# Four low halves of weight units, made by GpSimd in place of VectorE

## The chip, the cores and the metric

The kernel runs on one core of a Trainium2 chip. The metric is the device time of one execution in microseconds. Three runs of the kernel before took 2886.98, 2891.97 and 2892.22 us, with 2891.97 as median.

## The reference

The input x has 512 tokens of 1024 features, all in fp32. Two blocks follow each other. The first has two layers, each of them a feed-forward part, a mixer and a second feed-forward part:

```
mod = (silu(c) @ ada_w[i] + ada_b[i]);  shift, scale, gate = mod split
h = rms_norm(x, g) * (1 + scale) + shift
x = x + 0.5 * gate * swiglu(h, w_in, w_out)      # feed-forward, hidden size 2816
h = rms_norm(x, g) * (1 + scale) + shift
x = x + gate * mixer(h)                          # layer 0: pooling, layer 1: gated convolution
h = ...;  x = x + 0.5 * gate * swiglu(h, w_in, w_out)
```

The second block is one layer of attention beside gated linear attention over 512 tokens and 256 context tokens, followed by an MLP. The change doesn't touch it.

## The kernel before

All activations lie with features on the partitions: `X` is 128 x 8 x 512, the tile k of eight holding features 128 k to 128 k + 127 of all 512 tokens. A matrix product in fp32 accuracy is made of three products of a shorter type, fp32r. Each operand is split in a high half, the rounded value, and a low half, the difference to it; `products` (L1666) adds high times high, low times high and high times low into one PSUM bank.

The weights are cut into *units* of 128 x 2048 (an output unit of a feed-forward part has 1408 columns), numbered in the order in which they are used. Unit u goes through these stations, with buffers `W_RAW`, `W_HI` and `W_LO` in two slots, u mod 2:

- SyncE's queue loads it into `W_RAW` (`unit`, L439), as soon as the low half of unit u − 2 is made and its raw buffer free.
- ScalarE rounds it into `W_HI` (`split_hi`, L576), when it has landed and TensorE is through with unit u − 2, and counts `hi_done`.
- VectorE subtracts the two into `W_LO` (`split_lo`, L967), and counts `lo_done`. This semaphore is one counter for all units; those that wait on it take a count of u + 1 to mean that unit u is ready. So the low halves have to be made in the order of the units.
- TensorE waits for `lo_done` of u + 1 and runs its products: 48 matmuls for a unit of a feed-forward input, six for each of the eight feature tiles k.

Each engine works through its own list of instructions in order and waits on semaphores. VectorE's and ScalarE's lists in a unit are: low half of the next unit, then the work on the products of this one.

Ahead of each part stands a norm, numbered r = 0 to 7. ScalarE squares the tiles of `X`, VectorE sums them, TensorE sums over partitions (`norm`, L1690) and spreads the inverse root over a bank. Then `norm_split` (L1102) makes the normed input h in eight tiles: VectorE multiplies (`normed`, L1096), ScalarE adds the shift and rounds to the high half (`h_hi`, L623), VectorE makes the low half (`lo`, L1105) and counts `h_ready`. The first unit's products wait for `h_ready` tile by tile: step k of the unit needs `lo(k)`. So TensorE starts on the unit when the first of eight tiles is there. The first unit's own high and low halves were made before the norm. Those of the second unit are made inside the norm for r = 2 to 5, where `ahead` names this unit: ScalarE's `split_hi` stands after its tile 3, VectorE's `split_lo` after `lo(4)` (L1119).

Norms 2, 3 and 5 stand ahead of the feed-forward parts f = 1, 2 and 3, norm 4 ahead of the convolution mixer. In a feed-forward part `in_unit` (L1135) makes the low half of the next unit, for a middle unit also three row products of the modulation weights (`ada`, L979), and then the gate product of its own unit, `GT`, split into `G_HI` and `G_LO`.

GpSimd issues the loads of the modulation weights, in groups g = 1 to 8 of eight pairs (`ada`, L545). The first pair of group g is loaded when the last of group g − 1 has been used, the others when VectorE has used the pair before. Groups 3, 5 and 7 belong to the first halves of the feed-forward parts 1, 2 and 3. Beyond that GpSimd sets a few constants and stores some tiles. It does no arithmetic.

Of the kernel before, what the change touches and what calls it, by code (L numbers as in the profile page):

```python
# [32 lines left out]
ALU = mybir.AluOpType  # L33
ACT = mybir.ActivationFunctionType
F32 = mybir.dt.float32
# [25 lines left out]
U_FFN = [0, FFN_UNITS + 1, 2 * FFN_UNITS + 1, 3 * FFN_UNITS + 1 + 16]  # L61
U_POOL = FFN_UNITS
U_CONV = 3 * FFN_UNITS + 1
# [98 lines left out]
def at(n):  # L162
    return At(n)
# [22 lines left out]
def build(nc, ins, out):  # L186
    ctx_ = ExitStack()
    with ctx_:
        def sb(name, shape, dt=F32):
            return ctx_.enter_context(nc.sbuf_tensor(name, shape, dt))  # L190
# [8 lines left out]
        W_RAW = [sb(f"w_raw{s}", [P, FULL]) for s in range(2)]  # L199
        W_BASE = nc.sbuf_base  # L200
        W_RAW_LO = [nc.alloc_sbuf_tensor_at(f"w_raw_lo{s}", [P, FULL], F32R, offset=W_BASE - (2 - s) * FULL * 4) for s in range(2)]
        W_HI = [sb(f"w_hi{s}", [P, FULL], F32R) for s in range(2)]
        W_LO = [sb(f"w_lo{s}", [P, FULL], F32R) for s in range(2)]
# [126 lines left out]
        hi_done = sem("hi_done")  # L330
        lo_done = sem("lo_done")
# [201 lines left out]
        @block.gpsimd  # L533
        def _(pool):
            nc.gpsimd.memset(ONES[:], 1.0).then_inc(const_ready, 1)
            nc.gpsimd.memset(ONES_D[:, 0:1], 1.0 / D)
            nc.gpsimd.memset(ONES_D[:, 1:2], 1.0 / DV)
            nc.gpsimd.memset(ONES_HD[:], 1.0 / HD).then_inc(const_ready, 1)
            nc.gpsimd.memset(EPS_C[:], EPS).then_inc(const_ready, 1)
            pool.wait_ge(first_used, 16)  # L540
            for n in range(2):
                pool.dma_start(COND[n + 1][:], ins["conds"][n + 1:n + 2, :].broadcast_to([P, D])).then_inc(cond_2_landed, 16)
            pool.dma_start(POOL[:], ins["t_pool"]).then_inc(pool_landed, 16)

            def ada(g, k):  # L545

                wait(pool, ada_used[0], k + 8 * (g - 1))
                pool.dma_start(ADA[0][:], ins["ada_t"][:, bass.ds((k + (24 * g - 8)).v, 1), :]).then_inc(ada_landed[0], 16)
                if g < N_GROUPS:
                    wait(pool, ada_used[1], k + 8 * (g - 1))  # L550
                    pool.dma_start(ADA[1][:], ins["ada_t"][:, bass.ds((k.times(2) + 24 * g).v, 2), :]).then_inc(ada_landed[1], 16)

            for g in range(1, N_GROUPS + 1):
                if g == N_GROUPS:
                    pool.wait_ge(ada_used[1], 8 * (N_GROUPS - 1))
                    pool.dma_start(C_X[:], ins["ctx_2"]).then_inc(c_landed, 16)
                ada(g, at(0))
                with pool.Fori(0, 7) as i:
                    ada(g, At(1, i, 1))

            pool.wait_ge(evac_done, U_LR)
            nc.gpsimd.memset(W_GK[0:2 * RANK], 0.0).then_inc(wgk_zero, 1)
            pool.wait_ge(x_made, KD)
            pool.dma_start(X_HOME, X[:]).then_inc(x_stored, 16)
            for i in range(GH_):
                for m in range(2):
                    pool.wait_ge(at_made, 8 * i + 4 * m + 4)
                    pool.dma_start(AT_HOME[:, 2 * i + m, :], AT_S[:]).then_inc(at_stored, 16)
                for e in range(2):
                    pool.wait_ge(o_done, 2 * i + e + 1)  # L570
                    pool.dma_start(O_HOME[:, 2 * i + e, :], O_N[e]).then_inc(o_stored, 16)
# [394 lines left out]
        def _(dve):  # L966
# [135 lines left out]
            def norm_split(r, g, ahead=None, tiles=range(KD)):  # L1102


                def lo(k):  # L1105
                    dve.wait_ge(h_hi_made, H_BASE[r] + k + 1)
                    nc.vector.scalar_tensor_tensor(H_LO[:, k, 0:T], NT[k % 4][:], MODS[:, 24 * g + k:24 * g + k + 1],  # L1107
                                                   H_HI[:, k, 0:T].bitcast(F32), ALU.add, ALU.subtract).then_inc(h_ready, 1)
                if r != 6:
                    square_sums(r, tiles)  # L1110
                    rstd_diag(r)
                    dve.wait_ge(mod_done, g + 1)
                for k in range(KD):
                    if k >= 4:
                        dve.wait_ge(h_ready, H_BASE[r] + k - 3)
                    normed(r, k, NT[k % 4][:], GAIN[:, 8 * g + k:8 * g + k + 1])
                    if k >= 1:
                        lo(k - 1)
                    if ahead is not None and k == 5:  # L1119
                        split_lo(at(ahead))  # L1120
                lo(KD - 1)

# [6 lines left out]
            def ffn(f):  # L1129
                for half in range(2):  # L1130
                    g = FFN_GROUPS[f][half]
                    base = U_FFN[f] + half * (IN_UNITS + OUT_UNITS)
                    q0 = (2 * f + half) * FH

                    def in_unit(j):  # L1135
                        u, q = j + base, j + q0
                        if half or j.i is not None or j.base:
                            split_lo(u + 1)
                        if j.i is not None:
                            ada(g, j - 2)  # L1140
                        dve.wait_ge(silu_made, (q + 1).v)
                        nc.vector.tensor_tensor(GT[u.slot][:], SA[u.slot][:], BANK[2 * u.slot + 1][:], ALU.mult).then_inc(evac_done, 1)  # L1142
                        dve.wait_ge(evac_done, (u + 1).v)
                        tile = lambda b: b[:, bass.ds(j.v, 1), :].rearrange("p a t -> p (a t)")
                        nc.vector.tensor_copy(tile(G_HI), GT[u.slot][:]).then_inc(g_hi_made, 1)
                        dve.wait_ge(g_hi_made, (q + 1).v)
                        nc.vector.tensor_tensor(tile(G_LO), GT[u.slot][:], tile(G_HI).bitcast(F32), ALU.subtract).then_inc(g_ready, 1)
                        if f == 3 and half and j.i is None and j.base == 0:
                            ctx_sums()
                        if f == 3 and half and j.i is None and j.base == 1:  # L1150
                            ctx_diag()

                    each(dve, IN_UNITS, 2, 1, in_unit)

                    def out_unit(m):
                        u = m + (base + IN_UNITS)
                        split_lo(u + 1)
                        if m.i is None and m.base == 0:
                            modulation(g)
                        if half and m.i is None and m.base >= OUT_UNITS - 2:  # L1160
                            square_sums(FFN_NEXT[f], EARLY[m.base])
                            if f == 3:
                                final_sums(EARLY[m.base])
                        dve.wait_ge(pe_done, (u + 1).v)
                        if m.i is None and m.base == 0:
                            dve.wait_ge(mod_done, g + 1)
                        add_branch(m, BANK[2 * u.slot], FFN_NORM[f]).then_inc(evac_done, 1)
                        if f == 3 and half and m.i is None and m.base < 2:
                            ctx_split(range(4 * m.base, 4 * m.base + 4))

                    each(dve, OUT_UNITS, 2, 2, out_unit)
# [33 lines left out]
            def cv_unit(j):  # L1205
                u = j + U_CONV
                uu = U_T[u.slot]
                if j.i is not None or j.base:
                    split_lo(u + 1)
                dve.wait_ge(cv_c, (j + 1).v)  # L1210
                dve.wait_ge(cv_zero, 2)
                nc.vector.tensor_tensor(uu[:, 2:T + 2], C_T[u.slot][:], BANK[2 * u.slot + 1][:], ALU.mult).then_inc(evac_done, 1)
                dve.wait_ge(evac_done, (u + 1).v)
                cv = CV[:, bass.ds(j.v, 1), :].rearrange("p a t -> p (a t)")
                tap = lambda n: VECS[:, bass.ds((j + (VEC_COLS["conv_w"][0] + 8 * n)).v, 1)]
                nc.vector.tensor_scalar(cv, uu[:, 0:T], tap(0), None, ALU.mult).then_inc(cv_1, 1)
                dve.wait_ge(cv_1, (j + 1).v)
                nc.vector.scalar_tensor_tensor(cv, uu[:, 1:T + 1], tap(1), cv, ALU.mult, ALU.add).then_inc(cv_2, 1)
                dve.wait_ge(cv_2, (j + 1).v)
                nc.vector.scalar_tensor_tensor(cv, uu[:, 2:T + 2], tap(2), cv, ALU.mult, ALU.add).then_inc(cv_3, 1)  # L1220
# [386 lines left out]
            with dve.Fori(0, KD - 2) as i:  # L1607
                u = At(U_D + 4, i, 2)
# [683 lines left out]
```

## Time and profile before

| | |
|---|---|
| median of three runs | 2891.97 us |
| profiled execution | 2890.92 us |
| its span, first to last instruction | 2889.1 us |
| TensorE matmul busy | 2775.0 us, 96% |
| VectorE busy | 1519.1 us, 53% |
| ScalarE busy | 835.0 us, 29% |
| GpSimd busy | 75.6 us, 3% |
| mean granted TensorE clock | 0.978 of full speed |
| low halves on VectorE, L971 | 219 into `w_lo`, 2094 ns in the mean |

An execution's own time is a little longer than the span of its instructions. Busy time is that in which an engine has an instruction at work. Matmul ends are modelled, so consecutive matmuls overlap in the rows; the distance between two starts is the better measure of TensorE's pace. The clock of TensorE is granted in two levels, 2.4 GHz (1.00) and 1.2 GHz (0.50). A line number in a row is that of the kernel before. Where a row ends with brackets, the first number is the idle time of the engine ahead of the instruction, and behind the arrow stands what ended it.

### The profile page before, as it was taken

What the parts mean: (1) busy time and instruction counts of PE and PEld (TensorE: products, weight loads), DVE (VectorE), ACT (ScalarE), POOL (GpSimd) and SP (SyncE); (2) the same over time, 40 slices, a digit from 0 to 9 for tenths busy, and PEclk for the clock granted to TensorE, in tenths of its full rate; (3) what the DMA queues carried; (4) which work ended last, traced back from release to release, by engine and by line L of the source; (5) the groups of instructions that cost most, each with busy time, mean ns of one, the idle gap of its engine ahead of it and who ended that gap; (6) DMA issues with size and microseconds to landing.
All of it is one profiled execution on the core that took longest, in us unless ns stands there. A gap on an engine that the chain in (4) does not pass through costs nothing.

```text
span 2889.1 us, 33968 instructions
## 1 busy us (share of the span) xinstructions
PE 2775.0 (96%) x13286; PEld 2322.7 (80%) x13286; DVE 1519.1 (53%) x2054; ACT 835.0 (29%) x913; POOL 75.6 (3%) x151
## 2 busy tenths in 40 slices
PE   4999998999999999999999999999999999999999
PEld 3888876888878888788788887898898878778887
DVE  6735544735556367544563455657565533354343
ACT  3212232212231122321321423345545422222221
POOL 0000000000001000000000000000000000000000
PEclk9999997999999999999999999999999999999999
DMA  7634521635526355232363332111111342222322
GB/s 272 227 130 168 196 84 67 230 117 186 176 93 235 126 170 196 88 102 98 104 228 111 128 99 92 56 37 52 45 46 43 109 153 89 87 88 87 102 90 85
DMA packets 92932, 353.43 MB, mean 122 GB/s; under 512 B 10528, under 2 KB 11296, under 8 KB 84000
## 3 DMA queue, kind: packets, MB, share of 16 engines
q1 hardware_dynamic: 73120, 250.05, 25.9%
q0 software_dynamic: 19280, 101.23, 9.6%
q8 instruction: 71, 1.16, 0.2%
q10 hardware_dynamic: 432, 0.75, 0.1%
q14 instruction: 29, 0.24, 0.0%
HBM read 343.60 MB, written 8.39 MB: 122 GB/s over the span
## 4 chain that ended last, share of the span: by engine, by line
PE 93%; DVE 5%; ACT 1%; issue 1%; DMA 1%; SPq 0%; DVEq 0%; ACTq 0%
PE ps L1682 24%; PE ps L1684 24%; PE ps L1683 24%; PE ps L1818 4%; PE ps L1820 4%; PE ps L1819 4%; PE ps L2060 1%; PE ps L2054 1%; PE ps L2008 1%; DVE w_raw_lo L971 1%; DVE h_lo L1107 1%; DVE ada_first L976 0%; PE ps L1767 0%; PE ps L1701 0%; PE ps L1913 0%
## 5 line engine op out<-in xcount | busy, mean ns | idle before, releaser
L1682 PE MATMUL ps<-h_hi,w_hi 128*128 128x512 f32 x2016 | 792.6, 393 | 19.6 <-DVE h_lo L1107 15.9
L1684 PE MATMUL ps<-h_hi,w_lo 128*128 128x512 f32 x2016 | 790.3, 392 | 0.0
L1683 PE MATMUL ps<-h_lo,w_hi 128*128 128x512 f32 x2016 | 790.3, 392 | 0.0
L581 ACT CAST w_hi<-w_raw 128x2048 fp32r<-128x2048 f32 (+1 forms) x240 | 422.1, 1759 | 622.6 <-PE ps L1684 537.0
L971 DVE TENSOR_TENSOR w_lo<-w_raw,w_hi 128x2048 fp32r<-128x2048 f32 (+1 forms) x219 | 458.5, 2094 | 127.8 <-ACT w_hi L581 127.3
L1682 PEld LDWEIGHTS ps<-h_hi,w_hi 128*128 128x128 f32 x2016 | 382.6, 190 | 109.1 <-issue 27.9
L1683 PEld LDWEIGHTS ps<-h_lo,w_hi 128*128 128x128 f32 x2016 | 382.8, 190 | 80.1
L1684 PEld LDWEIGHTS ps<-h_hi,w_lo 128*128 128x128 f32 x2016 | 382.0, 189 | 80.2
L1682 PE MATMUL ps<-g_hi,w_hi 128*128 128x512 f32 x960 | 373.5, 389 | 0.0
L1684 PE MATMUL ps<-g_hi,w_lo 128*128 128x512 f32 x960 | 373.4, 389 | 0.0
L1683 PE MATMUL ps<-g_lo,w_hi 128*128 128x512 f32 x960 | 373.4, 389 | 0.0
L1127 DVE SCALAR_TENSOR_TENSOR x_res<-ps,gate,x_res 128x512 f32<-128x512 f32 (+1 forms) x120 | 87.5, 749 | 399.3 <-PE ps L1684 382.0
L645 ACT ACTIVATE silu_a<-ps 128x512 f32<-128x512 f32 x88 | 52.7, 599 | 682.6 <-PE ps L1684 682.5
L1142 DVE TENSOR_TENSOR g_t<-silu_a,ps 128x512 f32<-128x512 f32 x88 | 60.5, 688 | 343.5 <-ACT silu_a L645 343.5
L1683 PEld LDWEIGHTS ps<-g_lo,w_hi 128*128 128x128 f32 x960 | 180.2, 188 | 37.6
L1684 PEld LDWEIGHTS ps<-g_hi,w_lo 128*128 128x128 f32 x960 | 180.2, 188 | 37.3
L1682 PEld LDWEIGHTS ps<-g_hi,w_hi 128*128 128x128 f32 x960 | 180.2, 188 | 37.3
L976 DVE SCALAR_TENSOR_TENSOR ada<-ada,cond 128x1024 f32<-128x1024 f32 x176 | 207.9, 1220 | 2.1 <-DMA ada<-in_ada_t 2.1
L1818 PE MATMUL ps<-h_hi,w_hi 128*128 128x512 f32 (+3 forms) x304 | 122.3, 402 | 3.5 <-DVE h_lo L1107 3.5
L1820 PE MATMUL ps<-h_hi,w_raw_lo 128*128 128x512 f32 (+3 forms) x304 | 115.0, 378 | 0.0
L1819 PE MATMUL ps<-h_lo,w_hi 128*128 128x512 f32 (+3 forms) x304 | 115.0, 378 | 0.0
L1818 PEld LDWEIGHTS ps<-h_hi,w_hi 128*128 128x128 f32 (+1 forms) x304 | 57.6, 190 | 21.5 <-DVE h_lo L1107 7.4
(292 smaller groups left out, 2761.5 us busy)
## 6 DMA issues: line engine op xcount, KB each, us to landing
w_raw<-in_units SPq DMA_DIRECT2D x350, 512.0 KB, 4.5
ada<-in_ada_t POOLq DMA_DIRECT2D x56, 1024.0 KB, 6.5
w_raw<-in_units SPq DMA_DIRECT2D x128, 352.0 KB, 3.7
ada<-in_ada_t POOLq DMA_DIRECT2D x64, 512.0 KB, 5.0
ada_first<-in_ada_t SPq DMA_DIRECT2D x8, 1024.0 KB, 18.0
x_res<-in_x SPq DMA_DIRECT2D x4, 512.0 KB, 7.8
x_home<-x_res POOLq DMA_DIRECT2D x1, 2048.0 KB, 8.5
attn_home<-attn_out POOLq DMA_DIRECT2D x8, 256.0 KB, 2.3
```

Of the source, the lines that this page charges most:

```text
L581: nc.scalar.copy(W_HI[u.slot][:, 0:n], W_RAW[u.slot][:, 0:n]).then_inc(hi_done, 1)
L645: nc.scalar.activation(SA[u.slot][:], BANK[2 * u.slot][:], ACT.Silu).then_inc(silu_made, 1)
L971: nc.vector.tensor_tensor(w_lo(u)[:, 0:n], W_RAW[u.slot][:, 0:n], W_HI[u.slot][:, 0:n].bitcast(F32), ALU.subtract).then_inc(lo_done, 1)
L976: return nc.vector.scalar_tensor_tensor(tile, tile, 1.0, COND[cond][:], ALU.mult, ALU.mult, accum_out=MOD_SUMS[:, bass.ds(n.v, 1)])
L1127: return nc.vector.scalar_tensor_tensor(x, bank[:], GATE[:, bass.ds((m + 8 * gate).v, 1)], x, ALU.mult, ALU.add)
L1142: nc.vector.tensor_tensor(GT[u.slot][:], SA[u.slot][:], BANK[2 * u.slot + 1][:], ALU.mult).then_inc(evac_done, 1)
L1682: pe.matmul(dst, hi[:, k, c], rhs_hi(k), start=(k == 0), stop=False)
L1683: pe.matmul(dst, hi[:, k, c], rhs_lo(k), start=False, stop=False)
L1684: last = pe.matmul(dst, lo[:, k, c], rhs_hi(k), start=False, stop=(k == kt - 1))
L1818: pe.matmul(dst, a_hi, b_hi, start=first, stop=False)
L1819: pe.matmul(dst, a_hi, b_lo, start=False, stop=False)
L1820: return pe.matmul(dst, a_lo, b_hi, start=False, stop=last)
```

## The change

The low half of the second unit behind norms 2 to 5 is taken from VectorE's list and put in GpSimd's. These are the units `U_FFN[1] + 1`, `U_FFN[2] + 1`, `U_CONV + 1` and `U_FFN[3] + 1`. GpSimd does the subtraction behind the first pair of loads of groups 3, 5 and 7 (two of the four in group 7), after a wait for the unit's high half. VectorE, which makes the low half of the third unit, first waits until that of the second is counted, so that `lo_done` keeps its order. The other uses of `split_lo(at(ahead))` stay as they are.

```
+            POOL_SPLITS = {3: (U_FFN[1] + 1,), 5: (U_FFN[2] + 1,), 7: (U_CONV + 1, U_FFN[3] + 1)}
...
                 ada(g, at(0))
+                for u in POOL_SPLITS.get(g, ()):
+                    pool.wait_ge(hi_done, u + 1)
+                    nc.gpsimd.tensor_tensor(W_LO[u % 2][:], W_RAW[u % 2][:], W_HI[u % 2][:].bitcast(F32), ALU.subtract).then_inc(lo_done, 1)
                 with pool.Fori(0, 7) as i:
...
-                    if ahead is not None and k == 5:
+                    if ahead == 1 and k == 5:
                         split_lo(at(ahead))
...
                     def in_unit(j):
                         u, q = j + base, j + q0
+                        if f and not half and j.i is None and j.base == 1:
+                            dve.wait_ge(lo_done, u.base + 1)
                         if half or j.i is not None or j.base:
                             split_lo(u + 1)
...
             def cv_unit(j):
...
+                if j.i is None and j.base == 1:
+                    dve.wait_ge(lo_done, u.base + 1)
                 if j.i is not None or j.base:
                     split_lo(u + 1)
```

No norm passes the value 1 as `ahead`, so in `norm_split` the low half is not made any more.

## Rows read from the trace of the kernel before

**Rows 1.** The page, part 4: the chain that ended last, shares of the span.
```profile
PE 93%; DVE 5%; ACT 1%; issue 1%; DMA 1%; SPq 0%; DVEq 0%; ACTq 0%
```
**Rows 2.** Timeline, VectorE, norm 3: start us, us, instruction, tiles, idle before.
```profile
843.46 0.75 DVE L1107 SCALAR_TENSOR_TENSOR h_lo<-g_t,mods,h_hi 128x512 fp32r<-128x512 f32 x1 [0.56 <-ACT h_hi L627]
844.13 2.29 DVE L971 TENSOR_TENSOR w_lo<-w_raw,w_hi 128x2048 fp32r<-128x2048 f32 x1
...
846.99 0.75 DVE L1107 SCALAR_TENSOR_TENSOR h_lo<-g_t,mods,h_hi 128x512 fp32r<-128x512 f32 x1
```
**Rows 3.** Timeline, norm 4: ScalarE's high half; TensorE's step 4, start of unit 2.
```profile
1211.49 1.89 ACT L581 CAST w_hi<-w_raw 128x2048 fp32r<-128x2048 f32 x1
...
1217.24 0.39 PE L1682 MATMUL ps<-h_hi,w_hi 128*128 128x512 f32 x1
...
1222.68 0.39 PE L1682 MATMUL ps<-h_hi,w_hi 128*128 128x512 f32 x1
```
**Rows 4.** Timeline, TensorE, norm 3: steps 0, 4, 5, start of unit 2.
```profile
838.42 0.76 PE L1682 MATMUL ps<-h_hi,w_hi 128*128 128x512 f32 x1 [2.54 <-DVE h_lo L1107]
...
845.97 0.39 PE L1682 MATMUL ps<-h_hi,w_hi 128*128 128x512 f32 x1
...
847.79 0.50 PE L1682 MATMUL ps<-h_hi,w_hi 128*128 128x512 f32 x1 [0.30 <-DVE h_lo L1107]
...
852.01 0.39 PE L1682 MATMUL ps<-h_hi,w_hi 128*128 128x512 f32 x1
```
**Rows 5.** The same for norm 2.
```profile
471.23 1.88 ACT L581 CAST w_hi<-w_raw 128x2048 fp32r<-128x2048 f32 x1
...
476.80 0.39 PE L1682 MATMUL ps<-h_hi,w_hi 128*128 128x512 f32 x1
...
482.33 0.39 PE L1682 MATMUL ps<-h_hi,w_hi 128*128 128x512 f32 x1
```
**Rows 6.** The same for norm 5.
```profile
1400.92 1.88 ACT L581 CAST w_hi<-w_raw 128x2048 fp32r<-128x2048 f32 x1
...
1405.91 0.39 PE L1682 MATMUL ps<-h_hi,w_hi 128*128 128x512 f32 x1
...
1412.01 0.39 PE L1682 MATMUL ps<-h_hi,w_hi 128*128 128x512 f32 x1
```
**Rows 7.** Timeline, ScalarE, norm 3: the high half of the second unit.
```profile
840.92 1.88 ACT L581 CAST w_hi<-w_raw 128x2048 fp32r<-128x2048 f32 x1
```
**Rows 8.** Timeline, VectorE and GpSimd: a memset and its releaser.
```profile
1761.34 0.75 DVE L1127 SCALAR_TENSOR_TENSOR x_res<-ps,gate,x_res 128x512 f32<-128x512 f32 x1 [0.21 <-PE ps L1684]
...
1762.15 0.30 POOL L562 MEMSET w_gk<- 32x256 f32 x1 [85.28 <-DVE x_res L1127]
```
**Rows 9.** Timeline, GpSimd: the first modulation load behind norm 5.
```profile
1429.62 0.53 POOL L548 DMA_DIRECT2D ada<-in_ada_t  x1 [299.30 <-DVE ada L976]
```
**Rows 10.** Lines, GpSimd: two memsets (one that of rows 8), busy us and mean ns behind the bar.
```profile
L562 POOL MEMSET w_gk<- 32x256 f32 x1 | 0.3, 301 | 85.3 <-DVE x_res L1127 85.3
...
L535 POOL MEMSET ones<- 128x128 f32 x1 | 0.2, 204 | 0.3 <-POOLq L2282 0.3
```
**Rows 11.** Timeline, VectorE, first unit behind norm 3: one input, two inputs.
```profile
853.56 0.43 DVE L1145 CAST g_hi<-g_t 128x512 fp32r<-128x512 f32 x1
854.03 0.69 DVE L1147 TENSOR_TENSOR g_lo<-g_t,g_hi 128x512 fp32r<-128x512 f32 x1
```
**Rows 12.** Timeline, ScalarE: the cast of the fourth unit behind norm 3.
```profile
863.58 1.90 ACT L581 CAST w_hi<-w_raw 128x2048 fp32r<-128x2048 f32 x1
```
**Rows 13.** Windows: span, length, busy by engine (PE first), granted clock, DMA.
```profile
1386.10:1388.90 2.80, 0.00 (x0) 0.00 (x0) 2.09 (x3) 1.24 (x3) 0.00 (x0) 0.99 0.00 0
1388.90:1393.00 4.10, 3.58 (x16) 3.49 (x16) 0.15 (x1) 0.26 (x1) 0.00 (x0) 0.50 0.00 0
1786.10:1790.00 3.90, 3.79 (x31) 3.79 (x32) 3.90 (x7) 0.00 (x0) 0.00 (x0) 1.00 0.77 260
```
**Rows 14.** Timeline, TensorE: a short pause in the second block.
```profile
1786.21 0.39 PE L1818 MATMUL ps<-w_hi,h_hi 128*128 128x256 f32 x1 [1.32 <-DVE w_raw_lo L971]
```

More of the change, by code:

```diff
@@ L543, in _ @@
             pool.dma_start(POOL[:], ins["t_pool"]).then_inc(pool_landed, 16)
+            POOL_SPLITS = {3: (U_FFN[1] + 1,), 5: (U_FFN[2] + 1,), 7: (U_CONV + 1, U_FFN[3] + 1)}
             def ada(g, k):
@@ L557, in _ @@
                 ada(g, at(0))
+                for u in POOL_SPLITS.get(g, ()):
+                    pool.wait_ge(hi_done, u + 1)
+                    nc.gpsimd.tensor_tensor(W_LO[u % 2][:], W_RAW[u % 2][:], W_HI[u % 2][:].bitcast(F32), ALU.subtract).then_inc(lo_done, 1)
                 with pool.Fori(0, 7) as i:
@@ L1118, in norm_split @@
                         lo(k - 1)
-                    if ahead is not None and k == 5:
+                    if ahead == 1 and k == 5:
                         split_lo(at(ahead))
@@ L1136, in in_unit @@
                         u, q = j + base, j + q0
+                        if f and not half and j.i is None and j.base == 1:
+                            dve.wait_ge(lo_done, u.base + 1)
                         if half or j.i is not None or j.base:
@@ L1207, in cv_unit @@
                 uu = U_T[u.slot]
+                if j.i is None and j.base == 1:
+                    dve.wait_ge(lo_done, u.base + 1)
                 if j.i is not None or j.base:
```

## The prediction

> **What bounds the kernel now.** I read the page's chain first: 93% of the time that sets the end is TensorE, 5% VectorE [rows 1]. So the low halves that VectorE makes cost nothing by themselves; only where TensorE stands still for them, or for what is queued behind them, is there time to win. The diff touches four places, the norms r = 2, 3, 4 and 5, so I read the timeline of each engine in those stretches, norm 3 closest.
>
> Behind a norm TensorE goes through the first weight unit in eight steps k, and step k waits for `h_lo(k)`. VectorE makes `normed(k)` and `lo(k-1)` in turn, about 1.3 us for a pair, and after `lo(4)` the low half of the second unit, which holds it for 2.29 us [rows 2]. At the full clock a step takes TensorE 1.36 us (norm 4: 5.44 us from step 4 to the next unit, over four steps [rows 3]). TensorE starts at half clock and falls behind, so it has a reserve when the 2.29 us come. The reserve is almost enough: in norm 3 step 5 starts at 847.79 behind a wait for `h_lo`, 1.82 us after step 4 [rows 4].
>
> What the removal can give is therefore small and can be read off. Without any wait steps 4 to 7 take 5.44 us. From step 4 to the next unit it is 5.53 us in norm 2 [rows 5], 6.04 in norm 3 [rows 4], 5.44 in norm 4 [rows 3] and 6.10 in norm 5 [rows 6]. The excess is 0.09 + 0.60 + 0.00 + 0.66 = 1.35 us in all.
>
> **The change part by part.** *Removed:* four VectorE subtractions of 2.29 us. They lie beside TensorE's steps but for those 1.35 us, so this gives −1.35 us. What is late next is nothing: `lo(5)` would be done at about 845.6 in norm 3, 2.2 us ahead of where step 5 now begins.
>
> *Added, the subtraction on GpSimd.* It starts when ScalarE's `w_hi` is done, in norm 3 at 840.92 + 1.88 = 842.80 [rows 7]. GpSimd wakes quickly: the VectorE result that ends at 1762.09 starts a memset at 1762.15, 0.06 us later [rows 8]. Is GpSimd free by then? It must have issued the modulation weight loads that stand ahead in its queue; it has, for the first load behind norm 5 begins after 299 us of idleness, a stretch that holds norms 4 and 5 (one row of three that are alike) [rows 9]. Those behind it wait for VectorE's work in the third unit, which comes after the subtraction, so no load is moved.
>
> How long does it take? The trace has no GpSimd arithmetic. The memsets give the price of one pass: 301 ns for 256 columns and 204 ns for 128 make 0.76 ns a column and 0.107 us fixed [rows 10], so 2048 columns are 1.66 us for one pass, 3.21 for two, 4.76 for three. The instruction reads two tensors and writes one. Low end: 1.66 us, everything overlapped (VectorE's own 2.29 lies just above it). High end: 4.76 us. I take 4.76, since no row shows GpSimd laying one pass over another. The Trainium skill, "GPSIMD Engine Reference", section "Performance versus the Vector engine", gives 4497 ns for a two-input fp32 operation of this size; by that figure the sum below would be an estimated +6.2 us instead of +7.3. No run here shows it yet.
>
> When is it needed? The second unit starts at 852.01 in norm 3 [rows 4], 9.15 us after GpSimd can begin; the other norms leave the same 9 us. So the duration alone costs nothing.
>
> *What the two engines do to each other.* GpSimd reads two SBUF tensors just when VectorE has to make `lo(4)` to `lo(7)`, which also read two SBUF tensors each. VectorE's cast with one input takes 0.43 us for 512 columns, its subtraction with two takes 0.69 [rows 11]: with one input it moves nearly two elements in the time of one, so I read that it has two ways into SBUF and a two-input instruction fills both. Whether GpSimd has a third no row tells, as nowhere do both engines read at once. The low end is no effect, −1.35 us. The high end is that the first holds the other off until it is through. I take the high end, as the cast row speaks for two ways and none for a third. The Trainium skill, "SBUF — State Buffer", section "Who interferes with whom", says that a VectorE instruction with two SBUF inputs contends with a GpSimd instruction that reads SBUF, and that whichever came first has the shared ports for its whole length. No row of before shows it; by this rule the sum is +7.3, without it −1.35.
>
> The hold, worked out: GpSimd begins at 842.86 in norm 3, `lo(4)` not before 843.46, where ScalarE's `h_hi` releases it [rows 2]. So GpSimd is first, by 0.60 us. `lo(4)` then starts at 842.86 + 4.76 = 847.62. From the start of a `lo` to the TensorE step that waits for it is 0.80 us (846.99 [rows 2] to 847.79 [rows 4]), so step 4 starts at 848.42 instead of 845.97, 2.45 us late. The later `lo` follow at 1.32 us each and TensorE needs 1.36, so there is no further wait; step 4 to the next unit is now 5.44, and 0.60 comes back: 1.85 us lost. Same working for norm 2: 473.11 + 0.06 + 4.76 + 0.80 = 478.73 against 476.80, 1.93 − 0.09 = 1.84 [rows 5]. Norm 4: 1219.00 against 1217.24, 1.76 [rows 3]. Norm 5: 1408.42 against 1405.91, 2.51 − 0.66 = 1.85 [rows 6]. Sum **+7.3 us**; each microsecond of GpSimd's duration is worth 4. If `lo(4)` came first after all, `lo(5)` would be held instead, and step 5 would be late by about as much.
>
> *Added, the order wait.* VectorE waits in the second unit for the low half of it before it makes the third. Queued behind it are that low half and the unit's gate product. The half is due long before: with 4.76 us GpSimd is done at 847.6, and VectorE casts the product of the first unit at 853.56 [rows 11]. Price nothing; if GpSimd took over 9 us, TensorE itself would wait first.
>
> *Moved, the load of the fourth unit* into the freed raw buffer. SP's queue waits for the second unit's low half with it; that came at 844.13 + 2.29 = 846.42 in norm 3 and comes 1.2 us later now. ScalarE casts this unit at 863.58 [rows 12], 16 us on. Price nothing.
>
> The profiled execution took 2890.92 us, 1.05 under the median of the runs shown. 2890.92 + 7.3 = **2898.2 us**.
>
> **Rivals.** *Side by side:* the engines don't hold each other off. It decides at the port: then `lo(4)` runs at its old time, VectorE is 2.2 us ahead from there, and the result is 2890.9 − 1.35 = 2889.6, no change to a hair faster. For it: no row shows a hold. Against: the two-input instructions cover both of VectorE's reads.
>
> *Hold, and the clock falls too.* The TensorE stalls are 1.8 to 2.5 us. A pause of 2.8 us without a matmul was followed by a granted clock of 0.50, that is 1.2 GHz [rows 13]; one of 1.32 us [rows 14] was followed by 1.00, 2.4 GHz [rows 13]. The new stalls lie between. A start at half clock costs, in norm 3, 845.97 − 838.42 = 7.55 us for four steps in place of 5.44, 2.1 us [rows 4]. Two falls give 2902.4, four 2906.6. Against: two of the stalls are nearer to the short pause.
>
> *GpSimd much slower than three passes:* over 9.15 us TensorE waits at the second unit, 4 us for each microsecond above; at 11 us that is 2890.9 − 1.35 + 7.4 = 2897, with no hold at all. Nothing in the rows speaks for it but that no such instruction was seen.
>
> That the change doesn't do what it says would need GpSimd to be busy when `w_hi` is ready; its idle time excludes that [rows 9].
>
> **How the numbers follow.** Hold as forecast 0.44; hold with clock 0.15; side by side 0.32; GpSimd very slow 0.03; something unforeseen 0.06. A measurement tells about 0.2% from no change, 5.8 us. The forecast passes this bound only if GpSimd takes over 4.4 us; I give that three in five. Slower: 0.26 + 0.15 + 0.03 = 0.44. Faster by 5.8 us follows from no case: 0.05 for the unforeseen. Same: 0.51. The forecast's own range, with 3.2 to 5.2 us for GpSimd, is 2892 to 2900; the range over the cases goes from 2887.5 (side by side, less what runs scatter) to 2904 (hold, with two to three clock falls).
>
> **What would show it.** GpSimd should have four subtractions of four to five us, each starting within 0.1 us of ScalarE's `w_hi`. Hold: VectorE's `lo(4)` is long, or begins late, until GpSimd ends, and TensorE stands 1.8 to 2.5 us before step 4. Side by side: `lo(4)` of 0.75 us in the middle of GpSimd's instruction, and step 5 without a wait. The granted clock of steps 4 to 7 tells the second rival. A GpSimd duration under 3 us, or shared reads that only stretch both, would make the prediction wrong.

## The result, and the profile after

The changed kernel took 2899.21 us (median of 8 runs, 2896.14 to 2901.86), the kernel before 2891.07 us beside it (8 runs, 2886.98 to 2892.22). The ratio is 1.003, with 1.002 to 1.004 as 95% interval: slower by some 8 us. The profiled execution of the changed kernel took 2896.14 us, with a span of 2894.4 us.

GpSimd's groups by line hold one new row (busy us, mean ns, idle time before):

```profile
L562 POOL TENSOR_TENSOR w_lo<-w_raw,w_hi 128x2048 fp32r<-128x2048 f32 x4 | 18.3, 4580 | 492.7 <-ACT w_hi L586 492.7
```

Four subtractions of 4.58 us. The memset rows [rows 10] had to stand in for this one; 4.76 us had been taken from them.

The timeline of norm 3, ScalarE, VectorE and GpSimd, in the order of the stations:

```profile
844.61 1.89 ACT L586 CAST w_hi<-w_raw 128x2048 fp32r<-128x2048 f32 x1
...
846.58 4.58 POOL L562 TENSOR_TENSOR w_lo<-w_raw,w_hi 128x2048 fp32r<-128x2048 f32 x1 [85.50 <-ACT w_hi L586]
...
847.15 4.56 DVE L1112 SCALAR_TENSOR_TENSOR h_lo<-g_t,mods,h_hi 128x512 fp32r<-128x512 f32 x1 [0.56 <-ACT h_hi L632]
851.64 0.73 DVE L1105 SCALAR_TENSOR_TENSOR silu_a<-x_res,gain,ps 128x512 f32<-128x512 f32 x1
852.30 0.74 DVE L1112 SCALAR_TENSOR_TENSOR h_lo<-g_t,mods,h_hi 128x512 fp32r<-128x512 f32 x1
```

GpSimd begins 0.08 us after the cast ends at 846.50. `lo(4)` begins 0.57 us later and is recorded with 4.56 us, where it had 0.75 [rows 2]. It ends at 851.71; GpSimd ended at 851.16. The row doesn't say "waits": the profile shows a held instruction as a long one. In all four norms `lo(4)` takes 4.55 or 4.56 us.

TensorE in the same norm, first step, step 4 and second unit:

```profile
842.12 0.76 PE L1691 MATMUL ps<-h_hi,w_hi 128*128 128x512 f32 x1 [2.54 <-DVE h_lo L1112]
...
851.77 0.50 PE L1691 MATMUL ps<-h_hi,w_hi 128*128 128x512 f32 x1 [1.54 <-DVE h_lo L1112]
...
857.37 0.39 PE L1691 MATMUL ps<-h_hi,w_hi 128*128 128x512 f32 x1
```

Step 4 begins 0.06 us after `lo(4)` ends, 9.65 us after the first step; it was 7.55 before [rows 4]. The second unit begins 15.25 us after the first step, before 13.59. This distance can be compared between kernels and norms, since it begins with the same event, and the tables below go by it.

The granted clock in steps 4 to 7 of norms 2 and 3, the column before the last two (norms 4 and 5 have the same 1.00):

```profile
479.48:485.07 5.59, 5.59 (x25) 4.61 (x25) 3.34 (x5) 2.73 (x3) 0.00 (x0) 1.00 0.54 188
851.77:857.37 5.60, 5.60 (x24) 4.62 (x25) 3.34 (x5) 2.73 (x3) 0.00 (x0) 1.00 0.56 190
```

So in this execution the clock did not fall behind the stalls. The chain that ended last, shares by engine, against [rows 1]:

```profile
PE 91%; DVE 5%; ACT 1%; issue 1%; DMA 1%; SPq 0%; DVEq 0%; ACTq 0%
```

The two points between 93 and 91 would be some 58 us, far more than the change moved, so shares of whole percents can't be read for a few microseconds. By line, the query of the chain has `h_lo` at 1.1% against 0.5% before: 0.6 points are 17 us, the four `lo(4)` of 4.56 us that now stand in the chain, mostly in the place of matmuls that went on beside them.

### The profile page after: what moved, and what is told of

The parts are those of the page before. It is cut to its first block, busy times and chain, and to the rows that moved or that the text cites. A ratio compares the mean times of both kernels' runs of the same rounds, so it can differ in the third digit from the quotient of the medians.

```text
span 2894.4 us, 33974 instructions
## 1 busy us (share of the span) xinstructions
PE 2772.8 (96%) x13286; PEld 2320.0 (80%) x13286; DVE 1525.8 (53%) x2050; ACT 835.1 (29%) x913; POOL 94.1 (3%) x155
## 4 chain that ended last, share of the span: by engine, by line
PE 91%; DVE 5%; ACT 1%; issue 1%; DMA 1%; SPq 0%; DVEq 0%; ACTq 0%
PE ps L1691 24%; PE ps L1692 24%; PE ps L1693 24%; PE ps L1827 4%; PE ps L1828 4%; PE ps L1829 4%; PE ps L2069 1%; PE ps L2063 1%; DVE h_lo L1112 1%; PE ps L2017 1%; DVE w_raw_lo L976 1%; PE ps L1710 1%; PE ps L1776 0%; DMA ada_first<-in_ada_t 0%; PE ps L1922 0%
## 5 line engine op out<-in xcount | busy, mean ns | idle before, releaser
L976 DVE TENSOR_TENSOR w_lo<-w_raw,w_hi 128x2048 fp32r<-128x2048 f32 (+1 forms) x215 | 449.3, 2090 | 127.8 <-ACT w_hi L586 127.3
L1827 PE MATMUL ps<-w_hi,h_hi 128*128 128x256 f32 x240 | 70.2, 293 | 4.0 <-DVE w_raw_lo L976 4.0
```

What stands on the lines that cost most here:

```text
L976: nc.vector.tensor_tensor(w_lo(u)[:, 0:n], W_RAW[u.slot][:, 0:n], W_HI[u.slot][:, 0:n].bitcast(F32), ALU.subtract).then_inc(lo_done, 1)
L1827: pe.matmul(dst, a_hi, b_hi, start=first, stop=False)
```

## The experiments

The theory was that GpSimd's instruction, while it reads, keeps VectorE's second SBUF input out for its whole length. The rivals: that the half comes late because GpSimd makes it or because VectorE waits for it; that any access of GpSimd does it; that all of VectorE is shut out. From the first step to the start of the second unit, in us, in one profiled execution of each:

| kernel | norm 2 | norm 3 | norm 4 | norm 5 | sum |
|---|---|---|---|---|---|
| before | 13.59 | 13.59 | 13.69 | 13.59 | 54.46 |
| the change | 15.23 | 15.25 | 15.26 | 15.26 | 61.00 |
| e_last | 13.73 | 12.71 | 12.33 | 12.94 | 51.71 |
| e_twice | 16.84 | 15.38 | 15.38 | 15.37 | 62.97 |
| e_memset | 12.89 | 12.49 | 13.68 | 12.88 | 51.94 |
| e_copy | 13.66 | 13.65 | 13.65 | 13.65 | 54.61 |
| e_normed_first | 15.23 | 15.24 | 15.25 | 15.23 | 60.95 |
| e_behind_lo4 | 15.34 | 15.39 | 16.90 | 16.90 | 64.53 |
| e_behind_lo7 | 14.10 | 14.11 | 14.11 | 14.10 | 56.42 |
| e_pieces | 13.03 | 12.98 | 13.63 | 12.94 | 52.58 |
| e_three_quarters | 14.15 | 14.16 | 14.17 | 14.14 | 56.62 |
| e_half | 13.70 | 13.08 | 13.60 | 13.09 | 53.47 |
| e_last_again | 12.81 | 12.33 | 13.63 | 12.85 | 51.62 |

Seven of the kernels have a single time: e_twice 2895.26 us, e_memset 2890.29, e_copy 2896.47, e_normed_first 2898.72, e_behind_lo4 2897.29, e_three_quarters 2893.90, e_half 2889.82. The runs of the kernel before beside them went from 2884.83 to 2894.84, so one time can't tell 2 us. e_copy's is 5 us above the kernel before with the same sum in the norms, and its trace tells where most of that lies: the memset of [rows 8], at the end of the first block, starts 1.5 us later than before, and the rest comes behind it, in the second block, which no edit touches.

```profile
1763.66 0.30 POOL L571 MEMSET w_gk<- 32x256 f32 x1 [85.28 <-DVE x_res L1137]
```

From this memset to the end the thirteen profiled executions take between 1124 and 1131 us, e_copy the longest. The verdicts rest on the rows, and on times only where there are eight runs or more.

**e_last**, on the kernel before: the low half stays on VectorE, behind `lo(7)`.

```
-                    if ahead is not None and k == 5:
-                        split_lo(at(ahead))
                 lo(KD - 1)
+                if ahead is not None:
+                    split_lo(at(ahead))
```

> The kernel before, with VectorE's low half of the second unit moved behind lo(7); GpSimd does nothing new. Every theory: lo(4) to lo(7) follow at 1.3 us without the 2.29 us between, TensorE has no wait before step 5, first step to second unit is 13.5, 13.0, 13.7, 12.9 us in norms 2 to 5 in place of 13.6, 13.6, 13.7, 13.6, so -1.35 us in all, too little for the time to show. If it is slower than before, the gain side of the prediction's sum is wrong.

Measured: 2887.45 us against 2891.07, ratio 0.9992 (0.9982 to 1.0001; the two medians alone would give 0.9987). The timeline of norm 3:

```profile
846.04 0.75 DVE L1107 SCALAR_TENSOR_TENSOR h_lo<-g_t,mods,h_hi 128x512 fp32r<-128x512 f32 x1 [0.56 <-ACT h_hi L627]
...
848.69 1.63 DVE L1107 SCALAR_TENSOR_TENSOR h_lo<-silu_a,mods,h_hi 128x512 fp32r<-128x512 f32 x2
850.23 2.28 DVE L971 TENSOR_TENSOR w_lo<-w_raw,w_hi 128x2048 fp32r<-128x2048 f32 x1
```

The low half is ready at 852.51, and the second unit begins at 853.71, so it needn't stand in front of `lo(5)` at all. The sum is 2.75 us less than before, twice the 1.35 expected. The distance now follows the moment at which TensorE's clock rises. From 3.0 to 5.0 us behind the first step the granted clock, again the column before the last two, is still 0.50 in norm 2, which has 13.73 us, and already 1.00 in norm 4, which has 12.33:

```profile
473.20:475.20 2.00, 2.00 (x6) 1.51 (x6) 1.49 (x3) 2.00 (x3) 0.00 (x0) 0.50 0.00 0
1213.40:1215.40 2.00, 2.00 (x10) 1.62 (x10) 1.53 (x3) 2.00 (x3) 0.00 (x0) 1.00 0.00 0
```

Before, norms 2, 3 and 5 had 13.59 though step 2 began 5.25, 4.83 and 4.74 us after the first, so their clocks rose at different moments: `lo(5)` set the time.

**e_twice**, on e_last: GpSimd makes the half as in the change, VectorE makes it again behind `lo(7)`, and TensorE waits for VectorE's.

```
                 ada(g, at(0))
+                for u in ...:                 # the same four units
+                    pool.wait_ge(hi_done, u + 1)
+                    nc.gpsimd.tensor_tensor(W_LO[u % 2][:], ..., ALU.subtract).then_inc(side_done, 1)
...
                 if ahead is not None:
+                    dve.wait_ge(side_done, SIDE * (r - 1))
                     split_lo(at(ahead))
```

> GpSimd makes the four low halves as in the change, but VectorE makes them again behind its lo(7) and its count is the one that TensorE waits for. Hold: it doesn't matter who makes the half that is used; lo(4) takes 4.5 us again, TensorE stands 1.2 to 1.7 us before step 4, and first step to second unit is 15.2 us, plus 0.2 as VectorE's half now ends at the last moment. Rival (the time is lost because the half comes late from GpSimd, or through VectorE's new wait): both are gone here, so 13.0 to 13.7 us.

```profile
842.82 4.59 POOL L563 TENSOR_TENSOR w_lo<-w_raw,w_hi 128x2048 fp32r<-128x2048 f32 x1 [85.40 <-ACT w_hi L587]
...
843.39 4.56 DVE L1113 SCALAR_TENSOR_TENSOR h_lo<-g_t,mods,h_hi 128x512 fp32r<-128x512 f32 x1 [0.56 <-ACT h_hi L633]
```

The same `lo(4)` of 4.56 us, though nobody uses GpSimd's half, and 15.38 us in three norms: where the half is made and VectorE's new wait have no part in it. Norm 2 went past what was expected. There TensorE stood for 2.10 us before step 4, and the clock fell behind the stall, as the windows tell:

```profile
474.10:475.10 1.00, 1.00 (x4) 0.85 (x5) 1.00 (x2) 0.37 (x1) 0.00 (x0) 1.00 0.00 0
475.10:478.40 3.30, 3.30 (x9) 2.55 (x8) 3.17 (x5) 2.36 (x3) 0.00 (x0) 0.52 0.00 0
```

1.2 GHz for some 3 us, 16.84 us in place of 15.38: the second rival of the prediction, once, at 1.46 us.

**e_memset**, as e_twice, with writes in place of the subtraction (the zeros are overwritten by VectorE).

```
-                    nc.gpsimd.tensor_tensor(...)
+                    nc.gpsimd.memset(W_LO[u % 2][:].bitcast(F32), 0.0).then_inc(side_done, 1)   # three times, each behind the one ahead
```

> As e_last, but GpSimd writes zeros into the second unit's low half three times from the end of ScalarE's cast on (VectorE overwrites them behind its lo(7)): GpSimd writes SBUF for about 5 us and reads nothing. Theory that GpSimd's reads shut VectorE's second input out: lo(4) takes 0.75 us beside a memset, 13.0 to 13.7 us to the second unit. Rival, any access of GpSimd to SBUF does: lo(4) is stretched to the end of the memset at work, by 1.0 us or more.

```profile
842.77 5.55 POOL L566 MEMSET w_lo<- 128x2048 f32 x3 [84.66 <-ACT w_hi L590]
...
843.36 0.75 DVE L1116 SCALAR_TENSOR_TENSOR h_lo<-g_t,mods,h_hi 128x512 fp32r<-128x512 f32 x1 [0.57 <-ACT h_hi L636]
844.03 0.74 DVE L1109 SCALAR_TENSOR_TENSOR silu_a<-x_res,gain,ps 128x512 f32<-128x512 f32 x1
844.69 0.74 DVE L1116 SCALAR_TENSOR_TENSOR h_lo<-g_t,mods,h_hi 128x512 fp32r<-128x512 f32 x1
```

5.55 us of GpSimd writing lie over `lo(4)` and `lo(5)`, and both keep their 0.75 us. The rival that any access does it falls.

**e_copy**, as e_memset, with two copies:

```
+                    nc.gpsimd.tensor_copy(W_LO[u % 2][:], W_RAW[u % 2][:]).then_inc(side_done, 1)   # twice, the second behind the first
```

> As e_memset, with two copies of the raw unit into the low half on GpSimd in place of the memsets: one SBUF input, two to four us each. Theory that one read of GpSimd is enough: lo(4) stands until the first copy ends, and a later lo until the second does. Rival, only a two-input instruction of GpSimd holds VectorE off: lo(4) takes 0.75 us.

```profile
845.42 4.20 POOL L566 CAST w_lo<-w_raw 128x2048 fp32r<-128x2048 f32 x2 [85.28 <-ACT w_hi L590]
...
846.02 1.85 DVE L1116 SCALAR_TENSOR_TENSOR h_lo<-g_t,mods,h_hi 128x512 fp32r<-128x512 f32 x1 [0.57 <-ACT h_hi L636]
847.79 0.73 DVE L1109 SCALAR_TENSOR_TENSOR silu_a<-x_res,gain,ps 128x512 f32<-128x512 f32 x1
848.45 1.72 DVE L1116 SCALAR_TENSOR_TENSOR h_lo<-g_t,mods,h_hi 128x512 fp32r<-128x512 f32 x1
...
852.29 2.28 DVE L980 TENSOR_TENSOR w_lo<-w_raw,w_hi 128x2048 fp32r<-128x2048 f32 x1
```

The row of GpSimd holds two copies. The tile's view has their shortest, median and longest time in ns over the four norms:

```profile
L566 POOL CAST w_lo<-w_raw x8: 1894/2072/2247, 474.4 to 1406.1; 128x2048 fp32r<-128x2048 f32 x8
```

In each norm the first copy takes 1.89 to 1.90 us and the second, with `lo(4)` still at work when it starts, 2.24 to 2.25. So in norm 3 the first ends at 847.32 and `lo(4)` 0.55 us behind it, at 847.87; the second ends at 849.62 and `lo(5)` 0.55 us behind it, at 850.17. One input that GpSimd reads is enough.

The two holds of some 2 us are not free. TensorE waits 0.62 us for `lo(5)` in norm 3, and VectorE's half, which they push back, ends at 854.57, 0.06 us ahead of the second unit: this half sets the 13.65 us in norms 3 to 5. That the sum, 54.61, is near the 54.46 of the kernel before is chance; e_last, the same without GpSimd's copies, has 51.71.

**e_normed_first**, on the change: two instructions with one SBUF input are put where GpSimd runs.

```
                     normed(r, k, NT[k % 4][:], GAIN[:, 8 * g + k:8 * g + k + 1])
-                    if k >= 1:
+                    if k >= 1 and (ahead is None or k < 5):
                         lo(k - 1)
...
-                lo(KD - 1)
+                for k in range(KD - 1 if ahead is None else 4, KD):
+                    lo(k)
```

> The changed kernel with VectorE's order in the norms altered: normed(6) and normed(7), which read one SBUF tensor and one PSUM bank, stand ahead of lo(4). So normed(7) falls inside GpSimd's subtraction. Hold of the second SBUF input only: normed(7) takes 0.74 us, and lo(4) behind it still ends 0.55 us after GpSimd's 4.58, step 4 at 9.6 us from the first step, second unit at 15.2 us as in the change. Rival, GpSimd shuts VectorE out of SBUF altogether: normed(7) is stretched to some 4 us.

Measured: 2898.72 us in one run. `normed(6)` and `normed(7)` are one row of the timeline, as are `lo(4)` and `lo(5)`:

```profile
846.60 1.40 DVE L1105 SCALAR_TENSOR_TENSOR silu_a<-x_res,gain,ps 128x512 f32<-128x512 f32 x2
...
846.67 4.59 POOL L562 TENSOR_TENSOR w_lo<-w_raw,w_hi 128x2048 fp32r<-128x2048 f32 x1 [85.23 <-ACT w_hi L586]
...
847.92 4.56 DVE L1112 SCALAR_TENSOR_TENSOR h_lo<-g_t,mods,h_hi 128x512 fp32r<-128x512 f32 x2
```

Both `normed` are through in 1.40 us, at the pace that they had alone, 1.41, beside GpSimd's reading. The next instruction, `lo(4)`, with two SBUF inputs, stands until GpSimd ends at 851.26: the row of the two `lo` ends at 852.48, and the second of them takes the last 0.7 us of it. VectorE isn't shut out; its second input is.

**e_behind_lo4**, on the change: GpSimd begins one `lo` later.

```
                     pool.wait_ge(hi_done, u + 1)
+                    pool.wait_ge(h_ready, H_BASE[r_of[u]] + 5)   # r_of: the norm ahead of unit u, a table here
```

> The changed kernel, but GpSimd also waits for lo(4). Hold: lo(4) takes 0.75 us, lo(5) is held in its place, from 6.4 us after the first step to about 11.0; TensorE's stall moves from step 4 to step 5 and the second unit starts at 15.2 to 15.3 us again. Rival (only an instruction that meets GpSimd's start is slowed, or the cost was lo(4)'s alone): no step waits over 0.5 us, 13.0 to 13.7 us.

```profile
846.27 0.75 DVE L1113 SCALAR_TENSOR_TENSOR h_lo<-g_t,mods,h_hi 128x512 fp32r<-128x512 f32 x1 [0.56 <-ACT h_hi L633]
...
847.18 4.56 POOL L563 TENSOR_TENSOR w_lo<-w_raw,w_hi 128x2048 fp32r<-128x2048 f32 x1 [86.84 <-DVE h_lo L1113]
...
847.60 4.69 DVE L1113 SCALAR_TENSOR_TENSOR h_lo<-g_t,mods,h_hi 128x512 fp32r<-128x512 f32 x1
```

The hold moves on to `lo(5)`. In norms 2 and 3 the time is that of the change within 0.15 us. In norms 4 and 5 it is 1.6 us more than expected: TensorE goes on at 1.2 GHz behind the stall, here in norm 4 with 0.79 and then 0.63 us a matmul, against 0.39 before it.

```profile
1223.85 0.79 PE L1692 MATMUL ps<-h_hi,w_hi 128*128 128x512 f32 x1 [2.06 <-DVE h_lo L1113]
1224.44 0.63 PE L1693 MATMUL ps<-h_lo,w_hi 128*128 128x512 f32 x1
```

**e_behind_lo7**, the same with 8 in place of 5, so that GpSimd begins when VectorE is done with its two-input instructions.

> The changed kernel, but GpSimd waits for lo(7), so that no two-input instruction of VectorE lies beside it. Hold: all lo take 0.75 us, no step waits; GpSimd runs from 9.4 to 14.0 us after the first step, and TensorE, ready at 12.3 to 13.7, waits for it: second unit at 14.0 in all four norms against 13.6 before and 15.25 in the change, so +1.5 us in all, within what the time can tell of no change. If the loss came from making the half on GpSimd and not from the overlap, it would stay at 15 us or more.

Measured: 2893.93 us against 2891.4, ratio 1.0008 (0.9998 to 1.0018).

```profile
849.68 4.59 POOL L563 TENSOR_TENSOR w_lo<-w_raw,w_hi 128x2048 fp32r<-128x2048 f32 x1 [89.93 <-DVE h_lo L1113]
...
854.32 0.50 PE L1692 MATMUL ps<-h_hi,w_hi 128*128 128x512 f32 x1 [0.68 <-POOL w_lo L563]
```

Without the overlap the loss falls from 6.5 to 2.0 us, and what is left is another wait: the second unit's own, for the half, which puts its start at 14.1 us in every norm.

**e_pieces**, on the change: four subtractions of 512 columns.

```
-                    nc.gpsimd.tensor_tensor(W_LO[u % 2][:], ...).then_inc(lo_done, 1)
+                    for c in range(0, FULL, 512):
+                        piece = nc.gpsimd.tensor_tensor(W_LO[u % 2][:, c:c + 512], ...)
+                    piece.then_inc(lo_done, 1)
```

> The changed kernel with GpSimd's subtraction cut into four of 512 columns, about 1.2 us each. If VectorE gets in between two instructions of GpSimd: lo(4) takes 1.2 us, one or two later lo as much, none late for TensorE, second unit at 12.5 to 13.7 us, as fast as the kernel before or up to 3 us faster. If the pieces, which stand ready behind each other, keep the way in: lo(4) takes 4.5 us as in the change, 15.2 us.

Measured: 2890.46 us against 2891.4, ratio 0.9997 (0.9988 to 1.0007).

```profile
842.52 6.40 POOL L563 TENSOR_TENSOR w_lo<-w_raw,w_hi 128x512 fp32r<-128x512 f32 x4 [84.82 <-ACT w_hi L589]
...
843.09 1.27 DVE L1115 SCALAR_TENSOR_TENSOR h_lo<-g_t,mods,h_hi 128x512 fp32r<-128x512 f32 x1 [0.56 <-ACT h_hi L635]
844.29 0.73 DVE L1108 SCALAR_TENSOR_TENSOR silu_a<-x_res,gain,ps 128x512 f32<-128x512 f32 x1
844.95 1.12 DVE L1115 SCALAR_TENSOR_TENSOR h_lo<-g_t,mods,h_hi 128x512 fp32r<-128x512 f32 x1
845.99 0.74 DVE L1108 SCALAR_TENSOR_TENSOR silu_a<-x_res,gain,ps 128x512 f32<-128x512 f32 x1
846.65 2.82 DVE L1115 SCALAR_TENSOR_TENSOR h_lo<-silu_a,mods,h_hi 128x512 fp32r<-128x512 f32 x2
```

VectorE gets in between two instructions of GpSimd, even where the next of them stands ready. Each `lo` is held for a piece at most, and TensorE waits for none of them by more than 0.2 us. GpSimd pays: 6.40 us for what it does in 4.58 in one go. The tile's view has the pieces' shortest, median and longest time in ns:

```profile
L563 POOL TENSOR_TENSOR w_lo<-w_raw,w_hi x16: 1281/1736/1750, 473.1 to 1406.6; 128x512 fp32r<-128x512 f32 x16
```

In each norm the first piece, which begins ahead of any `lo`, takes 1.28 to 1.30 us, and the other three, each of which begins while a `lo` is at work, 1.73 to 1.75. So VectorE's `lo` holds GpSimd in turn, by some 0.45 us a piece.

**e_three_quarters** and **e_half**: GpSimd makes 1536 or 1024 columns at the place of the change, VectorE the rest behind `lo(7)`, after a wait for GpSimd's part.

```
+                    nc.gpsimd.tensor_tensor(W_LO[u % 2][:, 0:1536], ...).then_inc(side_done, 1)
...
+                    dve.wait_ge(side_done, SIDE * (r - 1))
+                    split_lo(at(ahead), 1536)        # from column 1536 on
```

> GpSimd subtracts 1536 of the 2048 columns at the place of the change, VectorE the other 512 behind lo(7). Hold for the length of GpSimd's instruction: that length is 3.5 us, lo(4) ends 0.55 us after it, at 8.5 us from the first step, step 4 at 8.5 and the second unit at 14.1 us; 1.15 us less than in the change for 1.1 us less of GpSimd. If the hold is a fixed time or depends on VectorE, 15.2 us.

> The same with 1024 columns each. Hold: GpSimd takes 2.3 us, lo(4) ends at 7.4 us from the first step, before TensorE comes to step 4; no wait, second unit at 12.5 to 13.7 us, as without GpSimd. Fixed hold: 15.2 us.

Three quarters, norm 3:

```profile
844.43 3.49 POOL L563 TENSOR_TENSOR w_lo<-w_raw,w_hi 128x1536 fp32r<-128x1536 f32 x1 [85.49 <-ACT w_hi L587]
...
845.00 3.48 DVE L1113 SCALAR_TENSOR_TENSOR h_lo<-g_t,mods,h_hi 128x512 fp32r<-128x512 f32 x1 [0.56 <-ACT h_hi L633]
```

Half, norm 3:

```profile
845.23 2.40 POOL L563 TENSOR_TENSOR w_lo<-w_raw,w_hi 128x1024 fp32r<-128x1024 f32 x1 [85.52 <-ACT w_hi L587]
...
845.80 2.38 DVE L1113 SCALAR_TENSOR_TENSOR h_lo<-g_t,mods,h_hi 128x512 fp32r<-128x512 f32 x1 [0.57 <-ACT h_hi L633]
```

`lo(4)` is as long as GpSimd's instruction makes it, 4.56, 3.48 or 2.38 us, and ends 0.55 to 0.56 us behind GpSimd each time. For 1.09 us less of GpSimd the second unit begins 1.10 us earlier (61.00 − 56.62 over four). At half the columns the hold ends at about the time at which TensorE needs `lo(4)`: in norms 2 and 4 there is no wait, as expected, but in norm 3 step 4 begins 1.62 us behind step 3 and in norm 5 1.45, against 1.36 without a wait.

**e_last_again**, e_last in more rounds, as a version to keep:

> VectorE's low half behind lo(7) once more, in more rounds: by its profile before it saves 2.75 us in the four norms, so a ratio near 0.9990; a ratio within 0.9995 to 1.0005 would mean that the saving is given back elsewhere.

Measured: 2888.29 us against 2891.76, ratio 0.9988 (0.9979 to 0.9997). By the medians it is 3.5 us faster than the kernel before, by the interval 0.9 to 6.1, where e_last's interval still reached no change; the change was 8 us slower than the kernel before. Its norms sum up to 2.84 us less than before.

## Why the prediction was right

*The mechanism* was the forecast's, and is shown: the hold follows GpSimd's instruction in place (e_behind_lo4), in length (e_three_quarters, e_half) and in kind (e_memset, e_normed_first), and doesn't depend on who uses the result (e_twice). The rival "side by side" falls with the 4.56 us of `lo(4)`, the rival of a very slow GpSimd with its 4.58 us. The forecast had taken the hold as the high end of two, on the cast row's word alone; e_normed_first and e_memset are what shows that it is the second SBUF input against a read. The rule of the Trainium skill, "SBUF — State Buffer", section "Who interferes with whom", that speaks against this change agrees with the runs in each of its parts that they touch: two SBUF inputs against a reading GpSimd, not against a writing one, and for the whole length of the instruction.

*The size.* The sum gave +7.3 us with 4.76 us for GpSimd; its own formula with the measured 4.58 gives 7.3 − 4 x 0.18 = 6.6. The four norms lost 61.00 − 54.46 = 6.54 us. So close an agreement is in part luck. Two terms of the hold were off and cancel: in norm 3 step 4 began 0.61 us behind GpSimd's end, not 0.80, since `lo(4)` ends 0.55 us behind that end, of the 0.75 us that it takes alone; and steps 4 to 7 took 857.37 − 851.77 = 5.60 us, not 5.44. The 4.76 us for GpSimd were 4% high, but what they stand on, passes laid end to end, is not what the runs show: e_copy's first copies, which read 2048 columns and write them, took 1.90 us, not the 3.21 of two passes, and hardly more than a memset of that size, 1.81. That the subtraction with its second input then takes 2.7 us more than the copy was not foreseen, and why it does is open. The Trainium skill's 4497 ns, "GPSIMD Engine Reference", section "Performance versus the Vector engine", was 2% low against the 4580 ns measured.

*What the norms don't explain.* Between the medians lie 8.1 us, with 5.8 to 11.6 by the interval. The 6.5 us of the norms lie inside it. The two profiled executions differ by 5.2, so outside the norms the one after was 1.3 us quicker. Its memset at the end of the first block starts 7.95 us later than that of [rows 8]: 6.5 us are the four distances and 1.4 lie elsewhere in the first block; behind it the execution is 2.7 us quicker, in the second block, which the change doesn't touch and whose length scatters by 7 us over the thirteen executions.

```profile
1770.10 0.30 POOL L567 MEMSET w_gk<- 32x256 f32 x1 [85.28 <-DVE x_res L1132]
```

Whether the clock falls behind a stall in some of the timed runs, as it did in e_twice and e_behind_lo4, is open: only the profiled execution shows it, and it had no fall.

*The gain of the removal* was mis-sized: 1.35 us by the waits before step 5, 2.75 and 2.84 in the two executions of e_last. The working took TensorE's arrival as given by the one trace. But where `lo(5)` sets the time, an early rise of the clock is hidden in the wait; without it each norm keeps what its clock gives, as the windows of e_last tell for two norms. The forecast did not suffer, as under the hold `lo(4)` sets the time in the same way, 15.23 to 15.26 us in all four norms.

*The order wait and the moved load* cost nothing, as priced. In the change the second unit of norm 3 begins with no wait for its half, at 857.37, 1.36 us behind step 7. VectorE makes the third unit's half without a pause behind the work on the first, and ScalarE casts the fourth unit 11.58 us after the second unit's start, against 863.58 − 852.01 = 11.57 before [rows 12], [rows 4]:

```profile
859.39 0.69 DVE L1154 TENSOR_TENSOR g_lo<-g_t,g_hi 128x512 fp32r<-128x512 f32 x1
860.07 2.29 DVE L976 TENSOR_TENSOR w_lo<-w_raw,w_hi 128x2048 fp32r<-128x2048 f32 x1
...
868.95 1.90 ACT L586 CAST w_hi<-w_raw 128x2048 fp32r<-128x2048 f32 x1
```

*The second rival*, the clock, was given a third of the forecast's chance. The stalls of the change, put at 1.8 to 2.5 us and 1.25 to 1.67 in the rows, left the clock alone; of five stalls of 2.0 to 2.3 us, in e_twice's norm 2 and in e_behind_lo4, three were followed by 1.2 GHz (2.01, 2.06 and 2.10 us) and two were not (2.12 and 2.33), so the length alone doesn't decide. A fall cost about 1.5 us, where the prediction had 2.1.

## What to carry to other kernels

Work that is moved from VectorE to GpSimd can be paid by the VectorE instructions that lie beside it: see first which of them read two SBUF tensors and which engine waits for them, and count the whole length of GpSimd's instruction as their delay. If it must be GpSimd, put it where VectorE reads PSUM or has nothing to do, or cut it into pieces shorter than the reserve. Look also for a later place on the same engine: here the half was not needed for 9 us, and moving it five instructions down was the better edit, 3.5 us faster than the kernel before in e_last_again.

## What the runs showed of the hardware

- A held VectorE instruction shows as a long one and ends 0.55 us behind GpSimd's end, of the 0.75 us that it takes alone.
- GpSimd's two-input subtraction in fp32 takes 4.58, 3.49 and 2.40 us for 2048, 1536 and 1024 columns, so 2.13 ns a column and 0.2 us; a copy of 2048 columns takes 1.90 us where no `lo` holds it, a memset 1.81.
- The hold goes both ways: a piece of 512 columns takes 1.28 to 1.30 us alone, and 1.73 to 1.75 where it begins while a `lo` is at work.
